# A fifth of eight expert pairs goes through memory instead of through scatter products

### What is the reference?

```python
a = silu(einsum('td,edh->teh', tok, w_gate[sl])) * einsum('td,edh->teh', tok, w_up[sl])   # 16 experts, 1024 -> 512
y = y + einsum('teh,ehd->td', a * gate_g[..., None], w_down[sl])                          # 512 -> 1024
```

### What does the change do?

`STORED` goes from 4 to 5, and the second tile's fetched rows are added at pair `STORED + 2` instead of `STORED + 3`. With pairs counted from 0, pairs 0 to 4 are now stored and 5 to 7 scattered (before: 0 to 3, and 4 to 7). The fetched rows are added in pairs 6 and 7 (before: 5 and 7). `y_rows` grows from 512 to 640 rows; the table that gives each expert its place in it has two more experts with one.

```diff
-STORED = 4
+STORED = 5
...
-            ADD_AT = (STORED + 1, STORED + 3)
+            ADD_AT = (STORED + 1, STORED + 2)
```

### What did one profiled run look like?

One profiled execution on the slowest core, in us unless ns is written; L12 is line 12 of the kernel. 1 busy time (PEld: TensorE's weight loads), 2 busy tenths in 40 slices (PEclk: granted clock), 3 DMA queues, 4 the chain that ended last, 5 costly groups with the idle time before them and its releaser, 6 DMA issues.

```text
span 818.0 us, 10369 instructions
## 1 busy us (share of the span) xinstructions
PE 799.1 (98%) x4190; PEld 434.8 (53%) x4190; DVE 326.3 (40%) x908; ACT 154.9 (19%) x418; POOL 19.4 (2%) x28
## 2 busy tenths in 40 slices
PE   8999999899999999999999999998999999999995
PEld 8987564454444434434498865545443444434342
DVE  2415694522121223235761448745221121414286
ACT  3010492300000000002211018703000001000113
POOL 1000000000000110000000000000000001100000
PEclk9999999999999999999999999999999999999998
DMA  9995305979999999999734932097999999999911
GB/s 358 426 376 182 138 20 206 387 310 422 427 430 428 428 422 427 429 424 423 290 140 180 369 123 104 2 374 307 390 424 431 426 428 423 425 428 429 426 55 51
DMA packets 23378, 263.57 MB, mean 322 GB/s; under 512 B 3160, under 2 KB 3160, under 8 KB 7840
## 3 DMA queue, kind: packets, MB, share of 16 engines
q1 hardware_dynamic: 20736, 254.72, 75.4%
q10 hardware_dynamic: 1440, 6.29, 1.9%
q0 software_dynamic: 1152, 1.87, 0.6%
HBM read 259.95 MB, written 5.24 MB: 324 GB/s over the span
## 4 chain that ended last, share of the span: by engine, by line
PE 92%; DVE 3%; ACT 2%; issue 2%; DMA 1%; SPq 0%; POOLq 0%; POOL 0%; DVEq 0%; ACTq 0%
PE ps L935 27%; PE ps L974 14%; PE ps L570 11%; PE ps L889 7%; PE ps L789 6%; PE ps L1027 5%; PE ps L577 5%; PE ps L898 3%; PE ps L596 3%; PE ps L742 2%; PE ps L768 1%; PE ps L865 1%; DMA ring<-w_in_dram 1%; PE ps L658 1%; PE ps L727 1%
## 5 line engine op out<-in xcount | busy, mean ns | idle before, releaser
L935 PE MATMUL ps<-ring,work 128*64 128x512 f32 x704 | 154.9, 592 | 0.0
L935 PEld LDWEIGHTS ps<-ring,work 128*64 128x64 f32 x704 | 50.4, 137 | 99.6 <-issue 99.0
L570 PE MATMUL ps<-hT,ring 128*128 128x256 f32 x416 | 90.7, 380 | 0.0
L570 PEld LDWEIGHTS ps<-hT,ring 128*128 128x128 f32 x416 | 78.7, 190 | 11.4 <-issue 0.8
L974 PE MATMUL ps<-ring,work 128*64 128x512 f32 x320 | 71.8, 597 | 0.0
L889 PEld LDWEIGHTS ps<-work,hT 128*128 128x128 f32 x512 | 59.1, 191 | 12.6 <-issue 12.6
L889 PE MATMUL ps<-work,hT 128*128 128x128 f32 x512 | 62.9, 277 | 0.0
L1781 DVE COPY work<-ps 128x512 f32<-128x512 f32 x16 | 11.1, 693 | 98.5 <-PE ps L974 98.5
L1770 DVE TENSOR_TENSOR work<-work,ps 128x512 f32<-128x512 f32 x16 | 11.0, 690 | 88.5 <-PE ps L935 88.5
L1137 ACT ACTIVATE work<-work 128x128 f32<-128x128 f32 x96 | 42.7, 448 | 12.9 <-DVE work L1465 12.9
L1766 DVE SCALAR_TENSOR_TENSOR work<-work,ps 128x512 f32<-128x512 f32 x16 | 11.0, 690 | 82.7 <-ACT work L1201 82.7
(11 more groups left out here) (271 smaller groups left out, 904.1 us busy)
## 6 DMA issues: line engine op xcount, KB each, us to landing
ring<-w_expert_gate_dram SPq DMA_DIRECT2D x26, 2048.0 KB, 17.4
ring<-w_expert_down_dram SPq DMA_DIRECT2D x20, 2048.0 KB, 23.9
ring<-w_expert_up_dram SPq DMA_DIRECT2D x18, 2048.0 KB, 15.2
work<-w_expert_down_dram SPq DMA_DIRECT2D x10, 2048.0 KB, 18.1
ring<-w_in_dram SPq DMA_DIRECT2D x9, 2048.0 KB, 14.9
work<-w_expert_up_dram SPq DMA_DIRECT2D x8, 2048.0 KB, 22.9
ring<-w_out_dram SPq DMA_DIRECT2D x4, 2048.0 KB, 9.0
costs<-w_expert_up_dram SPq DMA_DIRECT2D x4, 2048.0 KB, 20.4
```

The costliest lines, as they stand in the source:

```text
L570: m = mm(ps[:, bank, c:c + SEQ], w[:, k, col:col + P], hT[:, k, :], start=(k == 0), stop=(k == KT - 1))
L935: m = mm(ps[a * CAP:(a + 1) * CAP, b, :], xg[:, k, a * CAP:(a + 1) * CAP], w2[a][kp], start=(k == 0), stop=(k == KT - 1))
```

### How fast was the old version?

| what | before |
|---|---|
| median of 3 runs | 819.96 us |
| the profiled execution: its time, its span | 819.84 us, 818.0 us |
| TensorE busy | 799.1 us (98%) |
| VectorE, ScalarE, GpSimd busy | 326.3, 154.9, 19.4 us |
| read from memory, written to memory | 259.95 MB, 5.24 MB |
| granted TensorE clock, mean | 0.997 |
| 200 to 300 us: TensorE busy, DMA share, rate | 100.00 us, 1.01, 428 GB/s |
| 300 to 370 us: TensorE busy, DMA share, rate | 70.00 us, 1.01, 427 GB/s |

### What was predicted before the run?

It took TensorE and the DMA engines as both full, with the weight stream ending last: 1.3 us of delay in the first layer and 1.9 in the second, about 3, taken as 2.5 us, giving 822.5 us, range 818.8 to 824.6.

### Did it help?

New time over old: 1.0024, so close to no change.

The changed kernel takes 821.68 us (median of 10 runs, 821.34 to 822.11) against 819.71 us for the kernel before, run beside it. The ratio is 1.0024, interval 1.0015 to 1.0034: slower by 2.0 us. The profiled execution took 821.51 us, its span is 819.7 us (before: 819.84 and 818.0 us).

The account below looks back on a forecast made before the run.

Parts of the forecast that it names:

- What TensorE saves: Expert stage of each layer: one pair fewer scattered by products, 3.44 us of TensorE and one turning of the picks less.
- one turning of the picks: TensorE work of a scattering pair, claimed removed once in each layer, with no time given to it.
- That the saving becomes a wait: Last pair: second up piece lands at 761.1, needed at 761.84, so TensorE running 3.4 us earlier only waits for weights.
- The delay of the stream: Weight stream in each layer: one more store 1.3 us, additional fetched rows 0.6 us, so it ends 1.9 us later.
- The slack: Room before the stream's delay counts: 0.6 us allowed in the first layer, none in the second, leaving 1.3 and 1.9 us.
- rows that slip into gaps of the stream: Part of the stored and fetched rows was taken to fit the stream's gaps, lowering about 3 us to 2.5 us.
- The fetched rows: Second tile's rows are asked for one pair, over 25 us, before they are added; no wait expected.
- The strongest other way: Stream catches up when TensorE frees slots sooner; half of twice 3.44 us survives, 816.5 us; chance of faster 0.11.

### Why was the prediction right?

**The main cause.** In the kernel before, TensorE and the stream of weights end the expert stage almost together. TensorE's chain runs without a gap, and the last weight piece lands just before it is needed, with 1.3 us to win over both layers. The change takes 3.6 us of products per layer from TensorE, and it puts one more store and more fetched rows into DMA engines that are already full. Now the stream ends last, later than before, and TensorE waits for the up pieces of the last two pairs. Measured: the changed kernel 821.68 us; with the rows of the pair that the change moves neither stored nor fetched, 818.4 us, 1.3 us under the kernel before; with the change made and half of one pair's weights left out, 812.38 us, 7.3 us under the kernel before. (The halves are those of the same pair; with them left out and no change, the kernel took 819.66 us, as the kernel before.) The saving is real and hidden by the stream; the store and the fetch cost 1.6 us per layer.

**What TensorE saves.** The prediction took 3.44 us of products per layer, and one turning of the picks, to which it gave no time. That was right: two layers gave 7.3 us where the stream did not hide it. The turning is the missing 0.22 us per layer, in the chain before:

```profile
314.84 0.22 PE ps L915 x2
```

**That the saving becomes a wait.** The prediction read this from one piece: the second up piece of the last pair landed at 761.1 us and was needed at 761.84. That was right: in the changed kernel it was asked for 3.00 us earlier and landed 2.2 us later, at 763.3 (0.65 us of it is the later start of the second layer), and the products behind it start at 763.32. Waits appeared one pair earlier too, up to 1.81 us. They do not add to the end, as TensorE waits again, for the last piece.

**The delay of the stream.** The prediction priced the store at 1.3 us and the additional fetched rows at 0.6 us, 1.9 us per layer. The step held, with a size somewhat high. The store and fetch together measured 1.6 us per layer (821.68 less 818.4, halved): 2.0 us in the first layer and 1.3 in the second, by the last copy of `y` against the layer's first tanh in the two traces. Why the second layer has less is open. A store alone measured 1.2 us: with all eight stores of the kernel before made twice it was 8.3 us slower, and 1.3 us of slack had to be used up first.

**The slack.** This is the term that was mis-sized most. The prediction allowed 0.6 us in the first layer and none in the second. Measured, with the moved pair's rows neither stored nor fetched, it was 1.3 us over both, 1.0 and 0.3 us. The prediction's own terms give 3.8 us of delay less 0.6 us of slack, 3.2 us; 3.3 less 1.3 are the 2.0 us that were measured. It then took off about half a microsecond for rows that slip into gaps of the stream. The trace shows no such gaps (a DMA share of 1.01 from 200 to 370 us), so this step brought the forecast to 2.5 us, nearer to what was measured, by luck.

The second layer's slack of 0.3 us is less than the difference of landing and need in the trace of the kernel before, 0.7 us. With the moved pair's rows left out, the last piece landed 0.2 us later from the start of the layer, and 16 products that start after a wait take 3.65 us instead of 3.44. The two together are about the 0.4 us that were not won. The first layer's slack stood in the trace too: the last up piece, asked for at 325.55 us, landed at 359.75 us and was needed at 350.70 + 10.30 = 361.00, 1.25 us later. Of that, 1.0 us was won. The rows of the kernel before are:

```profile
325.55 0.33 SPq L412 DMA_DIRECT2D ring<-w_expert_up_dram  x1
...
ring<-w_expert_up_dram SPq DMA_DIRECT2D x1, 2048.0 KB, 34.2
...
350.70 13.74 PE ps L935 x64
```

**The fetched rows.** The prediction expected no wait for the second tile's rows, as they are asked for a pair ahead. That was right: VectorE did not wait for them, and with half of one pair's weights left out the change kept its full 7.3 us. VectorE did wait 1.2 us in two waits, but for rows of the first tile (before: one wait of 0.3 us); they are added ahead of the pair's tanh, for which VectorE waits next anyway. The timeline of VectorE in the changed kernel:

```profile
320.35 1.28 DVE L1733 SCALAR_TENSOR_TENSOR x<-xn,work,x 128x1024 f32<-128x1024 f32 x1
322.33 1.31 DVE L1733 SCALAR_TENSOR_TENSOR x<-xn,work,x 128x1024 f32<-128x1024 f32 x1 [0.71 <-DMA xn<-y_rows,dest_i]
325.77 0.69 DVE L1766 SCALAR_TENSOR_TENSOR work<-work,ps 128x512 f32<-128x512 f32 x1 [2.13 <-ACT work L1201]
```

**The strongest other way** was that the stream catches up once TensorE frees its places sooner, with half of the saving kept (816.5 us). It did not: the engines moved 428 GB/s between 200 and 300 us and 426 GB/s between 300 and 370 us, as before (428 and 427), while TensorE's busy time in the second of these windows fell from 70.00 to 66.27 us:

```profile
300.00:370.00 70.00, 66.27 (x326) 27.52 (x324) 21.19 (x36) 5.83 (x11) 4.17 (x4) 1.00 1.01 426
```

The Trainium skill's page "HBM Reference", section "Specifications (TRN2)", puts a core that streams alone at about 425 GB/s and says that its 16 DMA engines bound it; this case's traces agree, with 426 to 428 GB/s. That stores issued from ScalarE's queue delay loads issued from SyncE's is measured here, with 8.3 us for eight more stores. One more store and the larger fetch from GpSimd's queue cost 1.6 us per layer together; the fetch alone was not measured, and by difference from the 1.2 us of a store it is an estimated 0.4 us. The Trainium skill's "DMA: Bandwidth & Descriptors", section "Issuing engines are not separate DMA queues", says that all three run on the same 16 engines and interleave; the measured delay agrees. No run here moved the store to another queue.

### What carries over to other kernels?

A busy share of 98% does not say what a lighter load on that engine will win. Where a stream of loads is full too, take the last piece before the end, set the time at which it lands against the time at which it is needed, and read the difference as the most that a faster engine can win there. Here the differences were 1.25 and 0.7 us in the two layers, and 1.3 us of the 7.3 us saved were won. Moving work from TensorE to memory also moved the landing itself. In this kernel, trading products for memory traffic paid only where the stream had time to spare before that last piece: with one pair's weights halved, the same change was worth 0.9%.

### What did the runs show that was not expected?

The two limits lay closer than the page suggests. Taking 6.3 MB of loads per layer away, 14.7 us of the stream at 428 GB/s, left the time where it was (819.66 us), and taking 3.66 us per layer off TensorE gave 1.3 us; both together gave 7.3 us.

Waits for weights first showed not at the last piece but at the seventh pair's up pieces (0.23 and 1.81 us in the second layer). Gate pieces made TensorE wait in none of the pairs of the changed kernel.
